# Row buffers in three stages (four, six, eight) in place of two (five, nine), and a query quarter that keeps five chunks

## What was changed

Slots 0 to 23 go round four buffers, slots 24 to 59 round six, the rest round eight. The buffer that drops out of the ring (in the memory of `w_swkv`) holds `ffo`, `kk`, `vp` and `kd` of the second chunk's blocks, so that chunks 3 to 7 of query quarter 1 stay where they were loaded. Buffers 7 and 8, half of the output weights, come free at slot 24, since the second chunk's window part of the output product is done after slot 20 and not after slot 47; its sum goes to `xs[1]` on VectorE, and the recurrence's part is added later. Three semaphores are merged into others.

```diff
-RING = 5
-WIDE = 56
-BUFFER = [s % RING for s in range(WIDE)]
-BUFFER += [[5, 6, 7, 8, 1, 2, 3, 4, 0][(s - WIDE) % 9] for s in range(WIDE, PH * TOPK)]
+RINGS = ((24, (0, 1, 2, 3)), (60, (7, 8, 0, 1, 2, 3)), (PH * TOPK, (5, 6, 7, 8, 0, 1, 2, 3)))
+def buffers():
+    order, since = [], 0
+    for until, cycle in RINGS:
+        order += [cycle[(s - since) % len(cycle)] for s in range(since, until)]
+        since = until
+    return order
+BUFFER = buffers()
+BEFORE = [max([b for b in range(s) if BUFFER[b] == BUFFER[s]], default=None) for s in range(PH * TOPK)]
...
-        ez, rz, ff, lb_diag, ffo, kk, vp, kd = (gates_mem[:, n * HW:(n + 1) * HW] for n in range(DC))
+        ez, rz, ff, lb_diag = (gates_mem[:, n * HW:(n + 1) * HW] for n in range(4))
+        ffo, kk, vp, kd = ([m[:, at + n * HW:at + (n + 1) * HW] for m, at in ((gates_mem, 4 * HW), (pool_mem, 3 * DC * HW))] for n in range(4))
...
-        rings = [pool_mem[:, at:at + 2 * D] for at in (0, 2 * D, chunk, chunk + 2 * D, 3 * chunk)]
+        rings = [pool_mem[:, at:at + 2 * D] for at in (0, 2 * D, chunk, chunk + 2 * D)] + [None]
...
-            return (wq_b if k == 6 and c == KEPT else wq_of[k])[:, c]
+            return (wq_b if k == 6 and c >= KEPT else wq_of[k])[:, c]
...
-                for to in (slice(0, KEPT), slice(KEPT + 1, DC)) if unit == 6 else (slice(lo, hi),):
-                    load(wq_of[unit][:, to], a["w_query"][QUARTER[unit]][:, to], wq_in[unit])
+                to = slice(lo, KEPT if unit == 6 else hi)
+                load(wq_of[unit][:, to], a["w_query"][QUARTER[unit]][:, to], wq_in[unit])
...
-                if s >= WIDE + 4:
-                    pool.wait_ge(S["vd"], s - 9 + 1)
-                elif s >= WIDE:
+                if BEFORE[s] is not None:
+                    pool.wait_ge(S["vd"], BEFORE[s] + 1)
+                elif BUFFER[s] == 7:
+                    pool.wait_ge(S["ysw"], 1)
+                elif BUFFER[s] == 5:
                     pool.wait_ge(S["y"], 2)
-                elif s >= RING:
-                    pool.wait_ge(S["vd"], s - RING + 1)
...
+            def first_x_of_window():
+                dve.wait_ge(S["ysw"], 1)
+                dve.wait_ge(L["wsw_in"], 48)
+                v.tensor_tensor(xs[1], xs[1], bank(B_Y[1]), ALU.add).then_inc(S["xsw"], 1)
...
             slot(21)
+            first_x_of_window()
             chosen(2, 4, 7)
...
+                    if n == 6:
+                        pe.wait_ge(S["xsw"], 1)
...
                 for c in range(lo, hi):
                     for half in range(2):
                         done = mm(bank(B_Y[g])[half * T:(half + 1) * T], mix[:, c, :], wout[:, part * HG + c, half * HW:(half + 1) * HW],
-                                  start=(part == 1 and c == 0), stop=(part == 0 and c == HG - 1))
+                                  start=(c == 0 and (part == 1 or g == 1)), stop=(c == HG - 1 and (part == 0 or g == 1)))
...
             slot(20)
+            mixed_out(1, 1, mix_sw, 0, 4)
             values(5, 6, 8)
...
             slot(47)
-            mixed_out(1, 1, mix_sw, 0, 4)
             slot(48)
```

More of the change, by code:

```diff
@@ L221, in build @@
         w_q, w_gate, w_swq, w_swkv = streamed(0, HW), streamed(2 * chunk, HW), streamed(chunk, HW), streamed(3 * chunk, KV)
-        rings = [pool_mem[:, at:at + 2 * D] for at in (0, 2 * D, chunk, chunk + 2 * D, 3 * chunk)]
+        rings = [pool_mem[:, at:at + 2 * D] for at in (0, 2 * D, chunk, chunk + 2 * D)] + [None]
         rings += [wout[:, 2 * n:2 * n + 2, :].rearrange("p c n -> p (c n)") for n in range(4)]
-        u, vr = [r[:, 0:D] for r in rings], [r[:, D:2 * D] for r in rings]
+        u, vr = ([None if r is None else r[:, at:at + D] for r in rings] for at in (0, D))
         wq_a = wq_a_mem[:].rearrange("p (c n) -> p c n", c=DC)
@@ L244, in kk_of @@
         def kk_of(n):
-            return st_flat if n in (5, 7) else kk
+            return st_flat if n in (5, 7) else kk[n // 4]
         def bank(n, k=1, parts=None):
@@ L257, in build @@
         L = {n: sem(n) for n in ("g1_in wz0_in wz1_in wz2_in wz3_in wi0_in wi1_in wi2_in wi3_in lb_in q_in gate_in swq_in swkv_in tables_in levels_in sink_in far_in "
-                                 "wsw_in whg_in g2_in xs_in gf_in iota_in sk_in sk3_in out_sem").split()}
+                                 "wsw_in whg_in g2_in gf_in sk_in sk3_in out_sem").split()}
         x_in = [sem(f"x_in{n}") for n in range(BLOCKS)]
@@ L263, in build @@
         v_in = [sem(f"v_in{n}") for n in range(2)]
-        S = {n: sem(n) for n in ("gfp gf lexp lbd lbp lb own own_sb xn ss ms rs ready xg xp z cap ex f logf suf esuf acc kd i vp stp part qg e_silu x_silu silu "
+        S = {n: sem(n) for n in ("ysw xsw gfp gf lexp lbd lbp lb own own_sb xn ss ms rs ready xg xp z cap ex f logf suf esuf acc kd i vp stp part qg e_silu x_silu silu "
                                  "swq swkv kv_sb QT qT KT kT TR swT SC s p pn PT pT OT mixsw carry Dp E QK hs at kdv state bt bt_sb "
@@ L345, in queries_in @@
                     sp.wait_ge(S["i"], BLOCKS)
-                for to in (slice(0, KEPT), slice(KEPT + 1, DC)) if unit == 6 else (slice(lo, hi),):
-                    load(wq_of[unit][:, to], a["w_query"][QUARTER[unit]][:, to], wq_in[unit])
+                to = slice(lo, KEPT if unit == 6 else hi)
+                load(wq_of[unit][:, to], a["w_query"][QUARTER[unit]][:, to], wq_in[unit])
             def own_x(g):
-                load(xs[g], a["x_own"][g], L["xs_in"])
+                load(xs[g], a["x_own"][g], L["wsw_in"])
             def last_gain_in():
@@ L381, in _ @@
             projection_in(1, "i", 1)
-            gains_in(iota[:], "c_iota", "iota_in")
+            gains_in(iota[:], "c_iota", "sink_in")
             squares_input(2)
@@ L553, in decayed_keys @@
                 dve.wait_ge(S["esuf"], n + 1)
-                to = kdo if is_own(n) else kd
+                to = kdo if is_own(n) else kd[n // 4]
                 v.tensor_tensor(to[:], to[:], kk_of(n), ALU.mult).then_inc(S["kd"], 1)
@@ L559, in total_after @@
                 dve.wait_ge(S["suf"], n + 1)
-                own_first = ffo[0:1]
+                own_first = ffo[n // 4][0:1]
                 v.tensor_tensor(acc[0:1], bank(B_SUF)[0:1], own_first, ALU.add).then_inc(S["acc"], 1)
@@ L566, in total_carried @@
                 dve.wait_ge(S["acc"], n - n // 4)
-                s.step(v.tensor_copy(ffo[0:1], ff[0:1]))
+                s.step(v.tensor_copy(ffo[n // 4][0:1], ff[0:1]))
                 s.step(v.tensor_copy(ff[0:1], acc[0:1]))
@@ L582, in window_scores @@
                 if g == 0:
-                    dve.wait_ge(L["sink_in"], 32)
+                    dve.wait_ge(L["sink_in"], 48)
                 dve.wait_ge(L["far_in"], 16 * (g + 1))
@@ L645, in mixed @@
                                 hgnc[:].unsqueeze(2).broadcast_to([P, HG, T]), ALU.mult).then_inc(S["mixhg"], 1)
+            def first_x_of_window():
+                dve.wait_ge(S["ysw"], 1)
+                dve.wait_ge(L["wsw_in"], 48)
+                v.tensor_tensor(xs[1], xs[1], bank(B_Y[1]), ALU.add).then_inc(S["xsw"], 1)
             def first_x(g):
                 dve.wait_ge(S["y"], g + 1)
-                dve.wait_ge(L["xs_in"], 16 * (g + 1))
+                if g == 0:
+                    dve.wait_ge(L["wsw_in"], 48)
+                else:
+                    dve.wait_ge(S["xsw"], 1)
                 v.tensor_tensor(xs[g], xs[g], bank(B_Y[g]), ALU.add).then_inc(S["x1"], 1)
@@ L766, in first_rows @@
             def first_rows():
-                dve.wait_ge(L["iota_in"], 16)
+                dve.wait_ge(L["sink_in"], 48)
                 first_of = cand8.rearrange("p m n -> p (m n)")
@@ L1135, in log_forget @@
                     act.wait_ge(S["Dp"], HG)
-                f((ffo if is_own(n) else ff)[:], ff[:], ACT.Ln, bias=tiny[:]).then_inc(S["logf"], 1)
+                f((ffo[n // 4] if is_own(n) else ff)[:], ff[:], ACT.Ln, bias=tiny[:]).then_inc(S["logf"], 1)
             def decay_suffix(n):
@@ L1143, in decay_suffix @@
                     act.wait_ge(S["kdv"], 1)
-                f((kdo if is_own(n) else kd)[:], bank(B_SUF), ACT.Exp).then_inc(S["esuf"], 1)
+                f((kdo if is_own(n) else kd[n // 4])[:], bank(B_SUF), ACT.Exp).then_inc(S["esuf"], 1)
             def values(n):
@@ L1152, in values @@
                 act.wait_ge(S["ready"], batch_of(n) + 1)
-                f((vo if is_own(n) else vp)[:], bank(B_I), ACT.Copy, scale=stat[:, 2, n:n + 1]).then_inc(S["vp"], 1)
+                f((vo if is_own(n) else vp[n // 4])[:], bank(B_I), ACT.Copy, scale=stat[:, 2, n:n + 1]).then_inc(S["vp"], 1)
             def part_scaled(g):
@@ L1553, in suffix @@
                         pe.wait_ge(S["s"], 2)
-                    done = mm(bank(B_SUF), halves[:], ffo[:], start=True, stop=True)
+                    done = mm(bank(B_SUF), halves[:], ffo[n // 4][:], start=True, stop=True)
                 else:
@@ L1565, in state_step @@
```

(18 more changed lines are left out.)

## The program it belongs to

```python
def reference(x, norm1_g, w_in, hg_lb_logits, hg_norm_g, sw_sinks, w_out, norm2_g,
              peer_wq, peer_subkeys, peer_u, peer_v, final_norm_g):
    ...
        h = _rmsnorm(x, norm1_g[l])
        proj = h @ w_in[l]
        hg_out = _hgrn2_group(...)          # gated linear recurrence, 4 heads of 128
        sw_out = _swa_group(...)            # sliding-window attention with sinks, 8 heads of 64
        mixed = jnp.concatenate([hg_out, sw_out], axis=-1)
        x = x + mixed @ w_out[l]
        x = x + _peer(_rmsnorm(x, norm2_g[l]), peer_wq[l], peer_subkeys[l], peer_u[l], peer_v[l])
    return _rmsnorm(x, final_norm_g)

def _peer(h, wq, subkeys, u, v):
    # q = h @ wq; 16 best of 128 keys for each half of a head's query, 16 best of their 256 sums,
    # so 8 heads x 16 experts for a token, out of 16384
    ...
        act = jax.nn.gelu(jnp.einsum('td,thkd->thk', xb, u[ib]).astype(jnp.float32), approximate=False)
        a = (act * gb).astype(xb.dtype)
        return jnp.einsum('thk,thkd->td', a, v[ib])
```

## The kernel as it stood

| | |
|---|---|
| time, median of 3 runs | 574.82 us (574.77 to 576.42) |
| the profiled execution's own time | 572.53 us |
| its span, slowest core | 570.7 us (cores: 560.7 to 570.7) |
| TensorE busy | 447.1 us, 78% |
| VectorE busy | 338.6 us, 59% |
| ScalarE busy | 228.6 us, 40% |
| moved by DMA | 173.76 MB, mean 304 GB/s |
| of that the gathers' queue | 134.23 MB |
| chain that ended last | DMA 45%, TensorE 33%, VectorE 9%, ScalarE 7% |

### One profiled run, no edit

One profiled execution on the slowest core, in us unless ns is written; L12 is line 12 of the kernel. 1 busy time (PEld: TensorE's weight loads), 2 busy tenths in 40 slices (PEclk: granted clock), 3 DMA queues, 4 the chain that ended last, 5 costly groups with the idle time before them and its releaser, 6 DMA issues.

```text
span 570.7 us, 5676 instructions; the slowest of 8 cores (560.7 to 570.7 us)
## 1 busy us (share of the span) xinstructions
PE 447.1 (78%) x1812; PEld 169.8 (30%) x1812; DVE 338.6 (59%) x838; ACT 228.6 (40%) x595; POOL 152.9 (27%) x138
## 2 busy tenths in 40 slices
PE   3999999999996899987876976657746656655574
PEld 1443555546442343322333341201210111101121
DVE  2134458538589688778872687486457447543433
ACT  0233543320568555464563254325232442422223
POOL 0010210003123422433322283423242342333500
PEclk9899999999999799999797895955785595565769
DMA  8999924988999999999999999999999999999993
GB/s 245 309 326 314 299 85 138 268 272 246 314 330 309 295 330 330 320 313 315 328 345 339 331 299 336 346 343 340 339 325 333 342 326 346 339 337 332 345 335 114
DMA packets 26782, 173.76 MB, mean 304 GB/s; under 512 B 3905, under 2 KB 4161, under 8 KB 9090
## 3 DMA queue, kind: packets, MB, share of 16 engines
q0 software_dynamic: 18720, 134.23, 70.9%
q1 hardware_dynamic: 7954, 39.06, 21.5%
q10 hardware_dynamic: 80, 0.13, 0.1%
HBM read 172.88 MB, written 0.52 MB: 304 GB/s over the span
## 4 chain that ended last, share of the span: by engine, by line
DMA 45%; PE 33%; DVE 9%; ACT 7%; issue 3%; POOL 2%; POOLq 0%; SPq 0%; DVEq 0%; ACTq 0%
DMA pool<-peer_uv,rows 38%; PE ps L1507 7%; PE ps L1520 7%; PE ps L1837 6%; DVE pool L845 4%; DMA pool<-peer_uv,apart 4%; PE ps L1755 3%; PE ps L1619 2%; DMA xblk<-xT 2%; ACT L1290 1%; PE ps L1636 1%; PE ps L1640 1%; DMA wzi<-w_z 1%; ACT diag L1287 1%; POOL wout L446 1%
## 5 line engine op out<-in xcount | busy, mean ns | idle before, releaser
L1837 PE MATMUL ps<-pool,diag 128*64 128x512 f32 x384 | 123.3, 730 | 68.8 <-ACT diag L1287 68.0
L446 POOL DMA_INDIRECT pool<-peer_uv,rows x93 | 103.6, 1114 | 205.2 <-PE ps L1837 183.9
L1281 ACT ACTIVATE dots<-dots 128x1 f32<-128x1 f32 x128 | 25.8, 202 | 190.6 <-DVE pool L845 136.5
L845 DVE SCALAR_TENSOR_TENSOR pool<-pool,h 128x1024 f32<-128x1024 f32 x60 | 73.1, 1223 | 39.5 <-DMA pool<-peer_uv,rows 35.4
L1837 PE MATMUL ps<-wout,diag 128*64 128x512 f32 x128 | 56.6, 987 | 36.7 <-ACT diag L1287 36.7
L845 DVE SCALAR_TENSOR_TENSOR pool<-pool,xblk 128x1024 f32<-128x1024 f32 x36 | 44.1, 1225 | 49.0 <-DMA pool<-peer_uv,rows 47.7
L1837 PEld LDWEIGHTS ps<-pool,diag 128*64 128x64 f32 x384 | 22.6, 153 | 147.8 <-ACT diag L1287 129.4
L845 DVE SCALAR_TENSOR_TENSOR wout<-wout,xblk 128x1024 f32<-128x1024 f32 x28 | 34.3, 1226 | 38.8 <-DMA wout<-peer_uv,rows 38.8
L1507 PE MATMUL ps<-wzi,xblk 128*128 128x512 f32 x96 | 48.4, 645 | 9.0 <-DMA wzi<-w_z 9.0
L446 POOL DMA_INDIRECT wout<-peer_uv,rows x32 | 35.1, 1096 | 55.9 <-PE ps L1837 50.2
L1520 PE MATMUL ps<-wzi,xblk 128*128 128x512 f32 x96 | 48.2, 639 | 0.0
(11 more groups left out here) (282 smaller groups left out, 597.9 us busy)
## 6 DMA issues: line engine op xcount, KB each, us to landing
wout<-x SPq DMA_DIRECT2D x8, 512.0 KB, 18.3
wout<-w_out SPq DMA_DIRECT2D x2, 2048.0 KB, 16.3
xblk<-xT SPq DMA_DIRECT2D x6, 512.0 KB, 9.1
wzi<-w_z SPq DMA_DIRECT2D x4, 512.0 KB, 8.7
wzi<-w_i SPq DMA_DIRECT2D x4, 512.0 KB, 15.9
pool<-w_q SPq DMA_DIRECT2D x1, 2048.0 KB, 23.0
pool<-w_gate SPq DMA_DIRECT2D x1, 2048.0 KB, 28.9
pool<-w_swq SPq DMA_DIRECT2D x1, 2048.0 KB, 32.4
```

The lines of the kernel that those rows point to most:

```text
L446: pool.indirect_dma_start(rings[BUFFER[s]], None, a["peer_uv"], bass.IndirectOffsetOnAxis(ap=at, axis=0)).then_inc(uv_in[BUFFER[s]], 16)
L845: v.scalar_tensor_tensor(u[BUFFER[n]], u[BUFFER[n]], 1.0, h2[g], ALU.mult, ALU.mult, accum_out=dots[:, n:n + 1]).then_inc(S["dot"], 1)
L1281: s.step(f(dots[:, n:n + 1], dots[:, n:n + 1], ACT.Gelu))
L1837: done = mm(bank(B_ACC[g])[half * T:(half + 1) * T], diag[:, n % DIAGS], vr[BUFFER[n]][:, half * HW:(half + 1) * HW], start=(m == 0), stop ...
```

## Expected

The prediction took transfers to bound the kernel from 132 to 541 us. Its terms, -3.1 (bytes) + 5 (four buffers) - 4 (six buffers), gave about -2 us; leaning a little further, it forecast 572.0 us, range 565 to 579 us.

## Measured

Change in run time: +1.3%.

The kernel after took 581.81 us (579.86 to 584.19, 4 runs) beside 575.62 us for the kernel before (574.77 to 578.9, 4 runs). The ratio is 1.0133, with an interval of 1.0092 to 1.0174: slower, though by less than 2%, where a small gain was forecast.

A forecast was written before the change was run, and what follows sets the result against it.

The forecast's parts named there:

- the four-buffer stage costs about 5 us: Slots 0 to 24 lose a buffer; with hold and transfers partly shortening, a loss of about 5 us.
- the 16 us that the prediction worked out: Slots 0 to 24: with hold and transfer unchanged, four buffers give 4.05 us a slot, some 16 us lost over 20 slots.
- the 4 us at which the prediction feared a loss of over 12 us: Four-buffer stage latency bound at near 4 us a slot: over 12 us lost, about 579 us; chance of slower 0.28.
- the moved product has no cost: Window product moved to slot 20: the prediction gave it no term among its three.
- both nearly full up to 250 us: TensorE and VectorE up to 250 us: said to be nearly as full as the transfers.
- 1.05 MB less is worth 3.1 us: Second load of a query quarter, seven chunks to three: 1.05 MB saved at 0.338 MB per us, 3.1 us gained.
- transfers bound everything from 132 to 541 us: First to last gathered expert rows, 132 to 541 us: transfers bound the kernel, at a DMA share of 0.92 to 1.00.
- six buffers for slots 24 to 59 return about 4 us: Slots 24 to 59, six buffers for five: bringing 67 us from 318 to 323 up to 341 GB/s gains 4 us.
- the 17.4 us of waits for rows: From 217 to 284 us: VectorE was said to wait 17.4 us for rows, backing the gain from six buffers.
- eight late buffers in place of nine cost nothing: Later slots: about no cost, as DMA time is 1.00 taken and eight buffers still hold 24 us of transfers.

## Afterwards

### Why the prediction was wrong

The main cause: slots 0 to 23 are served by four row buffers in place of five, so VectorE waits for rows that could not be asked for earlier. Four buffers alone in the kernel before gave a ratio of 1.0118 (about 6.8 us), and giving the changed kernel its fifth buffer back took it from 1.0133 to 1.0040. The second cause is the window product moved to slot 20: alone it gave 1.0078 (about 4.5 us). Both together gave 1.0237; about 1.0% comes back from the six buffers and the smaller load. Of kernels that differ in one of the two alone, the buffer makes 0.9 to 1.6% and the product 0.8 to 1.2%; these ranges and their intervals overlap, but slot by slot the order is the same. The changed kernel starts VectorE's work of slot 20 7.2 us later than the kernel before (mean of four cores), with 7.5 us more of waits for rows, and the product adds 3.5 us by slot 24.

- **That the four-buffer stage costs about 5 us: right in kind, a little small.** The measured loss is 6.8 us by times and 6.2 us by the starts of slot 20. The reasoning held: landing times (from the issue of a gather to its last byte) fell from 9.5 to 8.0 us from 140 to 210 us, so that the loss stayed far below the 16 us that the prediction worked out for a gather and a hold of unchanged length. Up to slot 20 a slot took 3.35 us with five buffers, 3.66 us with four and 4.59 us with three, so that a buffer turned over in 16.8, 14.6 and 13.8 us (an estimate, slot time times buffers). The changed kernel took 3.7 us a slot there, not the 4 us at which the prediction feared a loss of over 12 us. With three buffers there was little left to shorten (a landing took 7.5 us), and the kernel took 5.3% more.
- **That the moved product has no cost, so that it got no term in the sum: this is the step that failed.** It was taken as part of a trade of buffers alone. In its new place the product takes 3.46 us of TensorE, and VectorE, which has the new sum next in its program, does nothing until it is done: idle for 4.30 us, then 0.69 us of work. The kernel before had no room for it there: from 217 to 250 us TensorE was busy for 30.17 of 33 us and VectorE for 28.07, and the prediction itself called both nearly full up to 250 us. Beside that, the gather of slot 24 waits for the product to release its memory, and all later gathers stand behind it on the same engine: no gather was issued from 223.15 to 230.59 us. Nor did the old place, between slots 47 and 48, give the time back: with the product moved and nothing else, the lag was 2.1 us at slot 44 and 2.6 us at slot 64. Why not is open; in the kernel before the product stood on the chain there too, for 5.49 us.
- **That 1.05 MB less is worth 3.1 us, since transfers bound everything from 132 to 541 us: not borne out in size, and not settled.** Loading those bytes again in the changed kernel moved the ratio by 0.23%, about 1.3 us, and the start of the last slot by 0.5 us on four cores and 1.8 us on all eight; the interval of the run is too wide to exclude 3 us. The premise is too broad. At a DMA share of 0.97 from 217 to 250 us, the chain of waits through the slowest core of the kernel before went through no transfer from 215 to 251 us (a piece of it stands below). But the load in question is issued only at 250.44 us, and there the chain did go through gathers, for 14.49 us from 251.71 and for 10.82 us from 275.45 us; on every core it went through a gather issued between 249 and 276 us. After the change VectorE waited only 0.4 us for rows between slots 28 and 44 (5.1 us before), and from 240 to 290 us no core's chain went through a gather. With the bytes loaded again three of eight did, so the bytes are worth something on some cores. What they would be worth with the old five buffers no run shows. The Trainium skill (Perfetto Trace Analysis, "Identifying the Most-Contended Engine") warns that with 16 DMA engines occupancy misleads, and asks for HBM utilization in its place; the trace agrees as to the share, which stood at 0.97 at 318 GB/s and at 1.00 at 341 GB/s.
- **That six buffers for slots 24 to 59 return about 4 us: about right.** Of two kernels with four buffers, the early product and the full load, the one with six and then eight buffers after slot 24 had a ratio lower by 0.81% (1.0156 against 1.0237), 4.6 us, than the one with five and then nine. The intervals overlap, and the lags at the last slot differ by 4.5 us. One reading behind it was off: the 17.4 us of waits for rows belong to the gathers issued from 217 to 327 us; those issued from 217 to 284 us made VectorE wait 6.0 us.
- **That eight late buffers in place of nine cost nothing: agrees.** From slot 64 to 127 the lag of the changed kernel went from 8.2 to 7.8 us.

The sum had -3.1 + 5 - 4. With what the runs measured it reads +13.6 (four buffers and product together; 6.8 and 4.5 alone), -4.6 (the buffers after slot 24) and -1.3 (fewer bytes), which gives +7.7 us beside the measured 7.6 us. That this closes proves nothing more, as each of these kernels is one step from the next and the last is the changed kernel itself. The forecast sum of about -2 us missed by some 10 us: some 7 us are the product (13.6 less 6.8; 4.5 when alone), some 2 us the size of the loss from four buffers and some 2 us the bytes, less half a us that the later buffers gave more. The forecast time of 572.0 us and its range to 579 us missed by the product's term for the most part.

The chain of the kernel before around slot 22 (start, length, what), at a DMA share of 0.97; each step waits for the one before, and none is a transfer after the first:

```profile
205.51 9.41 DMA xblk<-xT
214.95 1.29 DVE xblk L488 x2
216.24 1.14 DVE pool L845 x2
...
219.22 1.24 DVE pool L845 x2
220.49 0.21 ACT dots L1281
```

The two parts of the load, in the queue's own timeline, and then the two transfers of the chain that follow it:

```profile
250.44 0.85 SPq L274 DMA_DIRECT2D wzi<-w_query  x2
```

```profile
251.71 14.49 DMA pool<-peer_uv,rows
...
275.45 10.82 DMA pool<-peer_uv,rows
```

### What to carry to other kernels

When a buffer is freed early by moving a product forward, price the product where it lands, and on every engine that then waits for it in program order. A high DMA share doesn't by itself make bytes worth their transfer time; see on the chain whether a consumer waits for rows at the time when those bytes flow, and whether another part of the change takes the same waits away. The turn of a full ring (hold and landing) overstates what one buffer less costs, as it shortens when fewer gathers are under way, but only so far: here the fifth buffer cost 7 us and the fourth another 23 us.

### What the runs showed that was not expected

The loss from buffers is steep: ratios of 1.0118 for four and 1.0529 for three. And a lag made in slots 0 to 24 is hardly worked off: with three buffers it was 27.3 us at slot 24 and 26.2 us at slot 127, although the later stages were the same as in the kernel before. Later VectorE waits for rows again (85.6 us between slots 64 and 127 in the kernel before, 84.1 us with three buffers), which fits a late start there being carried through at the pace of the transfers.
